# Re-ordering VectorE, ScalarE and the loads of a two-stage decoder trunk on eight cores: squares, row squares, m loads, the last store, the taps

**Profiler page.** The page is one execution under the profiler, slowest core; times in us unless marked ns, Lnnn a source line. Parts: engine busy times, 40 slices in busy tenths (PEclk is TensorE's granted clock), DMA queues, the critical chain, the costliest instruction groups (busy, mean ns, idle before and its releaser), DMA issues.

```text
span 1098.6 us, 18888 instructions; the slowest of 8 cores (1087.3 to 1098.6 us)
## 1 busy us (share of the span) xinstructions
PE 1027.0 (93%) x4644; PEld 457.5 (42%) x4644; DVE 827.4 (75%) x1178; ACT 760.0 (69%) x1234; POOL 210.1 (19%) x524
## 2 busy tenths in 40 slices
PE   3668899999999999999999999999998999999994
PEld 0223344444444444444444444444443444444442
DVE  4599989888978888987897898888423666766665
ACT  3898887777868777877787767776244566565653
POOL 3322521110111111011011001100002322332221
PEclk9978999999999999999999999999998999999997
DMA  8964995346225524412432221112775788787893
GB/s 157 196 125 85 127 194 148 102 96 155 69 59 134 140 64 109 145 56 59 125 116 60 77 57 52 46 39 58 233 255 139 165 181 227 212 206 193 213 203 109
DMA packets 102458, 142.45 MB, mean 130 GB/s; under 512 B 41408, under 2 KB 63040, under 8 KB 102208
## 3 DMA queue, kind: packets, MB, share of 16 engines
q1 hardware_dynamic: 86192, 120.61, 39.2%
q0 software_dynamic: 14288, 19.01, 13.1%
q10 hardware_dynamic: 1872, 1.63, 0.8%
HBM read 123.51 MB, written 30.95 MB: 141 GB/s over the span
## 4 chain that ended last, share of the span: by engine, by line
PE 71%; DMA 10%; DVE 6%; issue 5%; ACT 4%; SPq 1%; DVEq 0%; ACTq 0%; POOLq 0%; POOL 0%
PE ps L581 53%; PE qs L658 7%; PE qs L671 7%; DMA y<-xr 5%; DMA xin<-x 2%; PE qs L678 2%; DMA mI<-m_scr 1%; DVE bx L875 1%; DMA w_m_sb<-xT 1%; PE ps L610 1%; PE ps L612 1%; DVE hT L864 1%; ACT L742 1%; DMA x<-xT 1%; SPq L353 1%
## 5 line engine op out<-in xcount | busy, mean ns | idle before, releaser
L581 PE MATMUL ps<-hT,w_f_sb 128*128 128x512 bf16 x1536 | 374.6, 389 | 6.3 <-DVE hT L864 3.2
L581 PEld LDWEIGHTS ps<-hT,w_f_sb 128*128 128x128 bf16 x1536 | 153.2, 100 | 200.1 <-issue 28.5
L581 PE MATMUL ps<-hT,w_m_sb 128*128 128x512 bf16 x1024 | 231.9, 379 | 4.9 <-DVE sgb L938 4.9
L875 DVE SCALAR_TENSOR_TENSOR bx<-xs,cst,bx 128x512 f32<-128x512 f32 x192 | 160.6, 836 | 76.4 <-ACT bx L751 62.3
L581 PEld LDWEIGHTS ps<-hT,w_m_sb 128*128 128x128 bf16 x1024 | 100.0, 98 | 126.4 <-issue 6.4
L658 PE MATMUL qs<-w_out_sb,mI 128*128 128x512 bf16 x512 | 118.5, 386 | 6.6 <-DMA mI<-m_scr 6.1
L581 PE MATMUL ps<-x,wp 128*128 128x512 bf16 x512 | 120.9, 379 | 0.0
L671 PE MATMUL qs<-w_pg_sb,x1T 128*128 128x512 bf16 x512 | 120.9, 379 | 0.0
L1034 DVE SCALAR_TENSOR_TENSOR th<-th,qs 128x512 f32<-128x512 f32 x64 | 44.0, 687 | 67.0 <-ACT th L838 67.0
L964 DVE TENSOR_TENSOR_SCAN be<-ba,carry,bx 128x512 f32<-128x512 f32 x64 | 82.2, 1284 | 15.4 <-DVE bx L881 15.0
L748 ACT ACTIVATE xs<-ps 128x512 f32<-128x512 f32 x64 | 38.0, 594 | 61.7 <-PE ps L581 61.5
(11 more groups left out here) (106 smaller groups left out, 1528.7 us busy)
## 6 DMA issues: line engine op xcount, KB each, us to landing
wp<-scr_wp SPq DMA_DIRECT2D x56, 384.0 KB, 3.7
xr<-x SPq DMA_DIRECT2D x32, 512.0 KB, 4.3
y<-xr SPq DMA_DIRECT2D x32, 512.0 KB, 5.2
xT<-xT SPq DMA_DIRECT2D x48, 256.0 KB, 4.0
xin<-x SPq DMA_DIRECT2D x22, 512.0 KB, 5.2
m_scr<-mT SPq DMA_DIRECT2D x64, 128.0 KB, 1.9
mI<-m_scr SPq DMA_DIRECT2D x16, 512.0 KB, 5.5
w_f_sb<-w_in POOLq DMA_DIRECT2D x24, 256.0 KB, 17.5
```

Of the source, the lines that this page charges most:

```text
L581: ins = e.matmul(bank[:], lhsT=w[:, k, :], rhs=src[:, k, :], start=(k == 0), stop=(k == nk - 1))
L875: e.scalar_tensor_tensor(out=y[:], in0=xs[q % 2][:, i:i + T], scalar=col(CW + i * 8 + q % 8), in1=y[:], op0=ALU.mult, op1=ALU.add).then_in ...
```

**Timings so far.**

- median of 3 runs: 1096.86 us (1093.51 to 1098.76)
- profiled execution: 1100.15 us; span of the slowest core 1098.6 us, cores 1087.3 to 1098.6 us
- busy, slowest core: PE 1027.0 us (93%), VectorE 827.4 (75%), ScalarE 760.0 (69%), GpSimd 210.1 (19%)
- stretch 0 to 60 us: PE busy 30.3 us, VectorE 31.7, ScalarE 38.0
- 60 to 140 us: PE busy 64.6 us, VectorE 73.8, ScalarE 70.3; granted clock 0.84, from 110 us 0.94
- 140 to 500 us: PE busy 354.7 of 360 us, VectorE 306.4, ScalarE 277.7
- 500 to 800 us: PE busy all of it
- 800 to 900, 900 to 1060 us: PE busy 96.9 and 156.5 us
- 1080 us to the end: PE busy 4.0 of 19 us

**Reference program.**

```python
h = rmsnorm(x, norm_g)                       # x: (16, 2048, 1024) f32
xa, ga, xb, gb, ma, mb = split(h @ w_in)     # 1024, 1024, 512, 512, 1024, 1024
xa = causal_depthwise_conv(xa, conv_w, conv_b)            # 4 taps
r = sigmoid(blockdiag(xa, w_a) + b_a);  i = sigmoid(blockdiag(xa, w_x) + b_x)
a = exp(-8 * r * softplus(-lam));  u = sqrt(1 - a*a) * (i * xa)
ya = scan(h[t] = a[t]*h[t-1] + u[t]) * silu(ga)
yb = scale * grouplinear(windowed_mean(xb) - xb, w_pool) * silu(gb)   # windows 2, 4, 8, 16
m = sigmoid(ma) * (ya @ P_lru) + sigmoid(mb) * (yb @ P_pool)
x = x + m @ w_out
x = x + sigmoid(rmsnorm(x, ple_norm_g) @ w_pg) * (p @ w_pe)
return rmsnorm(x, final_g)
```

**Patch.** Six parts. Of the eight squares of the second tile ScalarE keeps 0, 1, 6 and 7, and VectorE takes 2 to 5 in step 2, with the loads of x1 and the tree of sums re-cut to that. Row squares of tiles from the fourth on go to every second step (s = 0, 2, 4, 6 of eight, ending where they ended) instead of four steps in a row, and their loads go out one step more ahead. mI1 is placed where it can be loaded before the first stage's end; m loads are issued a step sooner, ahead of the load of x. The last tile's scaling and store are cut in halves, the second half's store going out on ScalarE's queue. In VectorE's step, the scan's input and the first norm go between taps 0 and 1, the second norm between taps 1 and 2. Loads of x at the start of the second stage are moved to later places.

```diff
--- before.py
+++ after.py
@@ -31,7 +31,7 @@
 NCST = 84
 HBA, HBX, HPSC, CH, MH, TMP, EP = 84, 92, 100, 104, 112, 113, 121
 ADDS = (0, 1, 3, 3, 3)
-SUMS = {2: ((0, 1, 0),), 3: ((2, 3, 0), (0, 4, 1)), 4: ((5, 6, 0), (0, 2, 3), (5, 7, 4), (0, 5, 6))}
+SUMS = {2: ((0, 1, 0),), 3: ((2, 3, 2), (4, 5, 4), (0, 2, 6)), 4: ((6, 7, 0), (4, 6, 9), (0, 4, 10))}
 
 
 def norms(q):
@@ -46,8 +46,10 @@
 
 def rows_at(q):
 
-    j, s = (q + 3) // 8 + 1, (q + 3) % 8
-    return 4 * (j - 2) + s if s < 4 and 2 <= j < NT else None
+    if 5 <= q < 9:
+        return q - 5
+    j, s = (q + 6) // 8 + 1, (q + 6) % 8
+    return 4 * (j - 2) + s // 2 if s % 2 == 0 and 3 <= j < NT else None
 
 
 def rms_at(q):
@@ -175,16 +177,16 @@
             w_out = sb2("w_out_sb", [128, 8, D], BF16)
             w_pg = sb2("w_pg_sb", [128, 8, D], BF16)
             w_pe = sb2("w_pe_sb", [128, 2, D], BF16)
-            xr = [sb2("xr%d" % i, [128, D], F32) for i in range(2)]
-            mI = [sb2("mI0", [128, 8, 256], BF16)]
+            xr = [sb2("xr0", [128, D], F32)]
+            mI = [sb2("mI%d" % i, [128, 8, 256], BF16) for i in range(2)]
 
             wst = sb2("wst", [128, D], F32)
             fg = sb2("fg", [128, D], F32)
             stage = [wst, fg]
-            xr += [sb2("xr%d" % i, [128, D], F32) for i in (2, 3)]
-
-            xr += [sb2("xr%d" % i, [128, D], F32) for i in (4, 5)]
-            mI += [sb2("mI%d" % i, [128, 8, 256], BF16) for i in (1, 2)]
+            xr += [sb2("xr%d" % i, [128, D], F32) for i in (1, 2)]
+
+            xr += [sb2("xr%d" % i, [128, D], F32) for i in (3, 4, 5)]
+            mI.append(sb2("mI2", [128, 8, 256], BF16))
             th = [sb2("th%d" % i, [128, 512], F32) for i in range(2)]
             x1b = [sb2("x1b%d" % i, [128, D], BF16) for i in range(3)]
             junk = [sb2("junk%d" % i, [128, D], BF16) for i in range(2)]
@@ -364,7 +366,7 @@
                     n = q - MLAG
                     if q < 5:
                         e.wait_ge(a_xs, q + 1)
-                        for k in {0: (0, 1), 1: (2, 3, 4), 2: (5, 6, 7)}.get(q, ()):
+                        for k in {0: (0, 1, 2), 1: (3, 4, 5), 2: (6, 7)}.get(q, ()):
                             load_x1(k)
                     if 3 <= q < 7:
                         load_rows(q - 3)
@@ -373,7 +375,7 @@
                             load_xT(2, k)
                     if 0 <= n - 1 < NQ:
                         store_m(n - 1)
-                    i = rows_at(q + 1)
+                    i = rows_at(q + 2)
                     if i is not None and i >= 4:
                         load_rows(i)
                     if 0 <= n < 8:
@@ -399,33 +401,35 @@
                         load_pg(q - NQ - GLAG + 1)
                     if q == NQ + GLAG + 2:
                         e.dma_start(out=w_pe[:], in_=scr_wpe).then_inc(d_wout, 16)
-                        load_x(1)
+                        load_m(1)
                     if q == NQ + GLAG + 4:
                         e.wait_ge(v_h, 8 * NT)
+                        load_x(1)
                         load_x(2)
-                        load_x(3)
 
                 for s, n in ((p_ha, NQ), (p_hb, NQ // 2), (p_ca, NQ), (v_m, NQ)):
                     e.wait_ge(s, n)
                 for b in range(2):
                     e.wait_ge(d_m[b], 16 * NQ // 2)
-                load_m(1)
+                load_x(3)
+                load_m(2)
                 e.wait_ge(a_wpg, 8)
                 e.dma_start(out=fg[:], in_=fg_d.partition_broadcast(128)).then_inc(d_st[1], 16)
                 for t in range(NU + 3):
+                    if t % 2 == 1 and t >= 3 and (t + 3) // 2 < 2 * NT:
+                        load_m((t + 3) // 2)
                     if 4 <= t + 2 < NU:
                         load_x(t + 2)
-                        if t % 2 == 0:
-                            load_m((t + 2) // 2)
                     if t < NU:
                         transpose_x1(t)
                     if t >= 3:
                         seq, r0 = rows2(t - 3)
                         a = (t - 3) % 6
                         e.wait_ge(v_y, t - 2)
-                        e.dma_start(out=y_d[seq, r0:r0 + U, :], in_=xr[a][:]).then_inc(d_y[a], 16)
+                        hs = slice(0, 512) if t == NU + 2 else slice(0, D)
+                        e.dma_start(out=y_d[seq, r0:r0 + U, hs], in_=xr[a][:, hs]).then_inc(d_y[a], 16)
                 for a in range(6):
-                    e.wait_ge(d_y[a], 16 * len(range(a, NU, 6)))
+                    e.wait_ge(d_y[a], 16 * (len(range(a, NU, 6)) + (a == (NU - 1) % 6)))
 
             @block.gpsimd
             def _(e):
@@ -598,7 +602,7 @@
                             project("xa", q, w_f[:, XA + s], hT[j % 3], 8)
                     if q == 5:
                         bank, full = claim1(e, "rb", 1)
-                        e.wait_ge(v_s1, 7)
+                        e.wait_ge(v_s1, 11)
                         e.matmul(bank[:], lhsT=ones[:], rhs=sq1[0], start=True, stop=True).then_inc(full, 1)
                     r = q - 1
                     if 0 <= r < NQ:
@@ -811,9 +815,9 @@
                             filled1(e, "ga", NQ - 1)
                         e.wait_ge(d_st[k % 2], 16 * (k // 2 + 1))
                         e.activation(out=w_pg[:, k, :], in_=stage[k % 2][:], func=AF.Copy, scale=col(G2 + k)).then_inc(a_wpg, 1)
-                    for k in {1: (0, 1), 2: (2, 3, 4), 3: (5, 6, 7)}.get(q, ()):
+                    for k in {1: (0, 1), 3: (6, 7)}.get(q, ()):
                         e.wait_ge(d_xc[k], 32)
-                        if k == 4:
+                        if k == 6:
                             e.wait_ge(v_h, 8)
                         e.activation(out=sq1[k], in_=x1[:, k, :], func=AF.Square).then_inc(a_s1, 1)
 
@@ -845,6 +849,10 @@
                             e.wait_ge(a_s3, i)
                         e.activation(out=junk[1][:], in_=xr[i % 6][:], func=AF.Square,
                                      accum_out=stat2[:, 2, i:i + 1]).then_inc(a_s3, 1)
+                seq, r0 = rows2(NU - 1)
+                a = (NU - 1) % 6
+                e.wait_ge(v_y, NU + 1)
+                e.dma_start(out=y_d[seq, r0:r0 + U, 512:D], in_=xr[a][:, 512:D]).then_inc(d_y[a], 16)
 
             @block.vector
             def _(e):
@@ -853,6 +861,7 @@
                     if j == 1:
                         src = x1[:, k, :]
                         e.wait_ge(a_rb, 4)
+                        e.wait_ge(d_xc[k], 32)
                     else:
                         n = norm_no[j, k]
                         src = xT[n % 3]
@@ -944,17 +953,28 @@
                             e.wait_ge(d_m[n % 2], 16 * (n // 2))
                         e.tensor_tensor(out=mT[n % 2][:], in0=tha[:], in1=thb[:], op=ALU.add).then_inc(v_m, 1)
                     if q < NQ:
-                        for i in range(3):
-                            tap(q, i)
-                    for c in now:
+                        tap(q, 0)
+                    if now:
+                        norm(*now[0])
+                    if 0 <= p < NQ:
+                        input_of_scan(p)
+                    if q < NQ:
+                        tap(q, 1)
+                    if len(now) > 1:
+                        norm(*now[1])
+                    if q < NQ:
+                        tap(q, 2)
+                    for c in now[2:]:
                         norm(*c)
+                    if q == 2:
+                        for k in (2, 3, 4, 5):
+                            e.wait_ge(d_xc[k], 32)
+                            e.tensor_tensor(out=sq1[k], in0=x1[:, k, :], in1=x1[:, k, :], op=ALU.mult).then_inc(v_s1, 1)
                     for a, b, n in SUMS.get(q, ()):
-                        e.wait_ge(a_s1, max(a, b) + 1)
+                        e.wait_ge(a_s1, 4 if b > 5 else 2)
                         if n:
                             e.wait_ge(v_s1, n)
                         e.tensor_tensor(out=sq1[a], in0=sq1[a], in1=sq1[b], op=ALU.add).then_inc(v_s1, 1)
-                    if 0 <= p < NQ:
-                        input_of_scan(p)
                     if 0 <= p < NQ:
                         sp, seq = p % 8, (p // 8) % NSEQ
                         e.wait_ge(v_u, p + 1)
@@ -1043,8 +1063,9 @@
                         if i == 0:
                             e.wait_ge(d_st[1], 80)
                         e.wait_ge(p_r3, 2 * i + 2)
-                        e.scalar_tensor_tensor(out=xr[i % 6][:], in0=xr[i % 6][:], scalar=stat2[:, 3, i:i + 1], in1=fg[:],
-                                               op0=ALU.mult, op1=ALU.mult).then_inc(v_y, 1)
+                        for hs in ((slice(0, 512), slice(512, D)) if i == NU - 1 else (slice(0, D),)):
+                            e.scalar_tensor_tensor(out=xr[i % 6][:, hs], in0=xr[i % 6][:, hs], scalar=stat2[:, 3, i:i + 1],
+                                                   in1=fg[:, hs], op0=ALU.mult, op1=ALU.mult).then_inc(v_y, 1)
     return nc
```

**Outcome.** The kernel needs nearly the same time, 0.31% less.

The kernel after took 1094.17 us (median of 20 runs), the kernel before 1097.59 us in the runs beside it; the ratio is 0.9969, interval 0.9957 to 0.9981. So it is 3.4 us faster, where 12 us were forecast. In some executions cores show stretches of 100 us and more at a granted clock of 0.81; such a core is left out of the stage times from the start of its stretch on and out of the means of core spans, and where the time of one run is given, none of its cores has one.

The account below looks back on a forecast made before the run. TensorE sets the pace from about 130 us, before that the chain conv input, taps, xcb, gate matmul; 1.5 + 2 + 3 + 6 + 1 = 13.5 us, less 1.5 for waits that move, gives 12 us: 1085 us, range 1078 to 1093.

Parts of the forecast that it names:

- The second stage: Second stage: loading m a step sooner removes 6.1 us of waits and 3.1 us of lower clock; about 3 return; 6 us.
- The squares: Start, step 2: VectorE, idle 5.99 us before the taps, takes four squares from ScalarE; 1.5 us won.
- VectorE's order: Start: filling gaps between taps and ahead of the scan gives about 0.5 us in some eight steps; halved to 2 us.
- The middle: Middle of the first stage: spreading the row squares removes half or more of the sgb and hT waits; 3 us.
- The end: End of the kernel: last scaling and store in halves on two queues; 1 us.
- The rival: Norm between taps holds xcb back every tile, costing TensorE 2 us in each of seven; 1106 us; chance of slower 0.06.

**Why 12 us were forecast and 3.4 came.**

**Main cause.** By one execution of each kernel, the change gained 4.8 us in one place, the middle of the first stage (675.5 to 670.7 us from the gate matmul of step 12 to the second stage's first matmul), and gave 1.3 us back in the start (147.4 to 148.7 us). The largest gain expected, in the second stage, did not come at the median core: the stage took 253.2 us before and 253.4 in a repeat of after. There a wait for m (1.9 to 6.1 us by core) turned into one wait for the first transposed tile (2.4 to 3.7 us). With that transpose issued ahead of the loads that stood before it, and nothing else changed, the wait was gone, the stage took 248.8 us, and one run took 1086.08 us, where one of the kernel before on the same chip took 1095.07. The longest second stage of any core went from 259.3 to 255.1 us.

**The second stage: 6 us forecast, nothing came at the median core, 4 us on the slowest core.** The step that failed is the sum "6.1 us of waits plus 3.1 us of lower clock, less 3 for the next wait". Two things were wrong in it.
- The size was that of one core. The kernel's time is that of the slowest core, and its row had 6.1 us of waits for m; the eight cores had 1.9, 6.1, 2.1, 5.3, 2.3, 3.3, 3.3 and 4.4 us, and the low clock just after the stage's start was on three of them only. Removing what differs between the cores mostly brings the slowest to the others: the longest second stage fell from 259.3 to 255.1 us, the median stayed (253.2, 253.4). Over ten and more executions beside each other the mean core gained 1.0 us (1089.0 to 1088.0), and the median of the slowest cores 2.3 (1092.8 to 1090.5).
- The next thing that TensorE needs was named, but a third of the gain was put against it. The transposed tile fixes when the w_pg matmuls start: 835.5 us before, 835.3 after, though the third tile's w_out matmuls began 3.2 us sooner (832.0, 828.8; medians). Behind this wait the clock falls as it did behind the other: 8 matmuls in 3.19 us instead of 1.89, on four of eight cores some 3.4 to 6.8 us at half the full clock. So at the median core all of it came back. The Trainium skill ("DMA: Bandwidth & Descriptors", Queues, rings and completion order) says that each DMA engine takes packets from its queues in turn, and from one queue in ring order. The trace agrees for the order: SP issued both the transpose and the loads, and the transpose landed 7.0 to 8.8 us after its issue behind three loads of 512 KB, 5.7 to 7.0 behind two (the kernel before), and 3.2 to 4.0 with none just ahead of it, where TensorE does not wait. Whether order in the queue or shared bandwidth counts for more was not tried.

**The squares: 1.5 us forecast, nothing came.** The step that failed took "VectorE idle for 5.99 us" as room for squares whose data was not there yet. ScalarE was freed as hoped: on one core of each kernel its part of the conv for step 3 started at 47.36 us instead of 50.02. But on VectorE the square of block 5 waited 3.95 us for x1's load, until 50.62, with the input gate's product and the taps behind it in program order, and the taps started at 53.10 instead of 50.90. The xcb of step 3 came at 55.5 us, and at 55.7 with the squares alone put back on ScalarE (medians; the cores differ by more). With them put back, step 6 starts at 88.2 us instead of 87.9.

**VectorE's order: 2 us forecast, 1.4 us lost in the start.** The gaps are real and a little larger than reckoned: 0.65 us a step in step 6, from the first tap to the scan (0.5 forecast). But the taps feed xcb, for which TensorE waits in the start, and they end 1.5 us later (4.00 us after the first began instead of 2.47) because norms and product stand between them. TensorE waited 1.81 us at that matmul, and none with the order put back. With the old order alone, steps 3 to 6 take 30.3 us instead of 31.5 and step 12 starts at 147.3 us instead of 148.7. The prediction named this and halved the gain for it; it should have followed the waiting chain, on which there was only the loss.

**The middle: 3 us forecast, 4.8 came.** The waits were the right ones, and the size was low. The waits for the sgb product (2.7 to 4.9 us by core, at about 165, 284 and 380 us) were gone on all cores of after's profile; in the repeat one of 0.2 to 1.8 us was left at 165 us on three cores. That the spread of the row squares does it is shown for the two later places only: with VectorE's old order and the spread kept, no core waits there. But it is not alone in it: with the spread undone only 1.3 us came back (0.2 to 0.8 us a wait at the later places, where it had been up to 1.5), so the new order or another part takes a share too. The 0.5 us that came back with the order undone prove nothing about the order, as its waits all stand at 164 us behind a late load, where the repeat of the unchanged kernel has them too. How the 4.8 us split was not tried.

**The end: 1 us forecast, nothing came.** From the last matmul to the end it took 14.6 us with the store whole and with the store in halves. The halves were done 0.42 us sooner (+10.08 instead of +10.50 us), and 4.3 us of waiting followed, in which GpSimd's closing DRAIN (8.84 us, begun beside its last small operation) still ran. It ends at +14.36, and the engines meet at +14.40. A store can't be the end's critical piece as long as that DRAIN runs past it. The Trainium skill ("DMA: Bandwidth & Descriptors", Anatomy of one DMA — SWDGE (gpsimd) path) gives a DMA that GpSimd issues a fixed cost of about 2 us whatever its size, most of it in the completion. These stores were issued by SP and ScalarE, and they agree in kind: 512 KB land in 2.6 us, 256 KB in 2.1, so halving the size saved 0.5 us.

**The rival.** The case for a slower kernel was that a norm between the taps waits for its xT or rbc in every tile, at 2 us of TensorE in each of seven. It happened in part. In the start one norm did wait 1.83 us for rbc with a tap behind it, on every core, but step 5 starts at 78.7 us in after and at 78.6 before. In the repeat a norm waited 1.0 to 3.6 us for xT at about 155 us on four of eight cores, and TensorE then 0.2 to 1.8 us for sgb on three; it was one tile and not seven. It is not the new order's doing, as with the old order five cores show the same.

**What stays open.** There is one trace of before, and its cores (median 1091.3 us) are 2 us over the mean of other executions (1089.0). In which stretch these 2 us lie can't be told, so the part of the 4.8 us that is usual may be smaller. The runs of the result gave 3.4 us (1097.59 to 1094.17), those beside the repeat 2.0 (1094.45 to 1092.42); both kernels were slower in the result's runs, after by 1.8 us and before by 3.1, and only for after is part of the reason seen (the lower clock at 135 to 163 us).

**What to carry to other kernels.**

A wait is worth only the time to the next thing its engine needs: put a time on that (here the first transposed tile, in the same queue behind three loads) before counting the gain, and issue the urgent transfer first. Read a wait on all cores before it enters a sum; the slowest core's row is the worst draw, not the typical one. An engine's idle time before a late load lands is no room for work that needs that load, and filling gaps in a chain that another engine waits for lengthens it even where the engine's own time gets shorter.

**What the runs showed of the hardware.**

- The end of a span was set by GpSimd: its DRAIN at the end of the block took 8.84 us in every trace (8837 to 8845 ns, eight cores of eight kernels' runs); it starts beside GpSimd's last operation, one of 0.55 us on a single column, and ends 0.04 us before the engines meet. It was the same with a store that ended 0.42 us sooner.
- Dependent operations on VectorE cost more than independent ones: three taps in a row, each waiting for the one before, take 2.47 us, 0.86 from the start of one to the next (2.47 less the last one's 0.75, over 2), against 0.66 from a tap to a norm that does not need it (86.73 to 87.39). Whether the result or the semaphore for it costs the 0.2 us was not tried.
- Beside the two levels of TensorE's clock a granted clock of 0.81 appeared, between 134 and 163 us on all eight cores in after's profile (15.2 us on cores 4 to 7, 12 to 13 us in two pieces on cores 0 to 3), for 144 to 162 us in all on some cores in others, and not in the profiled repeat of the same kernel. The Trainium skill ("TensorE: Matmul & The Clock Gate", Seeing it yourself) tells of a limiter at 13/16 that takes a whole die as long as three of its cores run dense matmuls; the value agrees (0.8125), but here all eight cores ran matmuls 93% of the time or more, and in before and in the repeat of after none fell to it (mean granted clock of a core 0.979 to 0.984), so the measurement decides.
